# Norms between down projections, weight loads in pieces, and half of the powers of C on GpSimd, in a hybrid encoder layer on eight cores

## The edit

The diff does the following.

- In both FFNs the norms of blocks 2, 3 and 4 are done between the downs of superblock 0: TensorE's part after downs 2, 6 and 10, DVE's after its additions 4, 8 and 12.
- In FFN1's superblock 1 the mixer's first two norms (columns 0 and 512) are done between the downs in the same way. The other three lie between tiles of the u pass. They have squares buffers of their own, so ACT can run ahead. The u pass first takes the 8 tiles of columns 0 to 1023 and then goes block by block, with four PSUM banks in its ring.
- `wd[0]` is loaded in eleven pieces of 256 KB, one behind the weights of each `hp` from 2 on, three behind the last.
- `ssm_d`, `ssm_log_dt`, `b_glu` and the lambdas are loaded as rows; TensorE transposes them together with the other parameters and DVE copies them out.
- `w_in`'s u columns have a buffer of their own, loaded before the last downs. q is loaded at the last down, k after the first u tile and v after GpSimd's share of the powers of C.
- GpSimd's rotations no longer wait for the last norm. ACT's copy of q's tile (2, 0) waits for the rotations.
- The copies `up` are gone (the powers are read in place, backwards, and `cN` is -C). `T0` is cleared by a DMA of zeros.
- The products of C with the powers: quarters 0 and 1 by DVE, 2 and 3 by GpSimd (`pool_s5_out_powers`), which needs what DVE writes first (`first`). TensorE's tables wait for both.
- The S5 gate products stand in every sixth slot. The second load of cached keys no longer waits for the last S5 product.

Several buffers have other places in SBUF for this.

```diff
-                if hp == (5 if f == 1 else 1) and si == 0:
+                if hp >= 2 and si == 0:
                     if f == 2:
                         G["p_mm"].wait_ge(e, (3, 7, 4))
                     else:
                         G["x_tr"].wait_ge(e, (4, 1))
-                    e.dma_start(out=self.wd[0][:, :].rearrange("p (h n) -> p h n", n=512),
-                                in_=wdv[:, :, 0:512]).then_inc(G["d_wdA"].sem, G["d_wdA"].up(f))
+                    g = G["d_wdA"]
+                    for c in (hp - 2,) if hp < 10 else (8, 9, 10):
+                        e.dma_start(out=self.wd[0][:, c * 1024:(c + 1) * 1024].rearrange("p (h n) -> p h n", n=512),
+                                    in_=wdv[:, 2 * c:2 * c + 2, 0:512]).then_inc(g.sem, g.up((f, c)))
+                    g.count[f] = g.n
...
-            if si == 0:
-                for (b, c0, c1) in self.ffn_blocks(1):
-                    self.pe_norm(e, ("f", f, b), c1 - c0)
             G["f_mul"].wait_ge(e, ring[-1])
...
                 m.then_inc(G["f_down"].sem, G["f_down"].up((f, si, half, b, oc)))
+                if si == 0 and n in (2, 6, 10):
+                    nb, n0, n1 = self.ffn_blocks(1)[n // 4]
+                    self.pe_norm(e, ("f", f, nb), n1 - n0)
+                if f == 1 and si == 1 and n in (2, 6):
+                    self.pe_norm(e, ("m", 512 * (n // 4)), 512)
                 for i in self.y_after(f, si, n):
                     self.pe_y(e, i)
...
+                if si == 0:
+                    self.dve_ffn_norm(e, f, n)
+                if f == 1 and si == 1 and n in (4, 8):
+                    self.dve_mix_norm(e, *TB[n // 4 - 1])
                 for i in self.y_after(f, si, n):
                     self.dve_y(e, i)
...
-    def mix_tiles(self):
+    def mix_tiles(self, what):
+        if what == "u":
+            return [(oc, c0, c1) for oc in range(4) for (c0, c1) in TB[:2]] + [(oc, c0, c1) for (c0, c1) in TB[2:] for oc in range(4)]
...
     def pool_mix(self, e):
         G = self.G
+        G["f_up"].wait_ge(e, (1, 1, NHC - 1, 4))
+        self.pool_win(e, 0, 0)
         G["f_down"].wait_ge(e, (1, 1, 1, 4, 7))
-        self.pool_win(e, 0, 0)
         self.pool_win(e, 1, 1)
+        G["m_mm"].wait_ge(e, ("u", 0, 0))
+        self.pool_win(e, 0, 2)
         self.pool_s5_rotations(e)
-        G["m_mm"].wait_ge(e, ("u", 3, 2048))
-        self.pool_win(e, 0, 2)
+        self.pool_s5_out_powers(e)
         G["m_mm"].wait_ge(e, ("q", 3, 2048))
         self.pool_win(e, 1, 3)
...
             m.then_inc(G["m_mm"].sem, G["m_mm"].up((what, oc, c0)))
+            if what == "u" and n in (2, 5, 7):
+                n0, n1 = TB[{2: 2, 5: 3, 7: 4}[n]]
+                self.pe_norm(e, ("m", n0), n1 - n0)
...
+        for n, (oc, c0, c1) in enumerate(self.mix_tiles(what)):
+            if both or self.u_on_act(n):
                 G["m_mm"].wait_ge(e, (what, oc, c0))
+                if what == "q" and oc == 2 and c0 == 0:
+                    G["s_e"].wait_ge(e, "all")
                 e.activation(out=self.mix_dst(what, oc, c0, c1), in_=self.mix_src(what, n, c1 - c0), func=AF.Copy
                              ).then_inc(G["m_put_act"].sem, G["m_put_act"].up((what, oc, c0)))
...
     def pe_mix(self, e):
         G = self.G
+        self.pe_mix_pass(e, "u", 0, 0)
         G["f_res"].wait_ge(e, (1, 1, 4, 7))
-        for (c0, c1) in TB:
-            self.pe_norm(e, ("m", c0), c1 - c0)
         self.pe_s5_c(e)
-        self.pe_mix_pass(e, "u", 0, 0)
+        G["m_put_act"].wait_ge(e, ("u", 3, 2048))
+        G["m_put_dve"].wait_ge(e, ("u", 2, 2048))
         self.pe_mix_pass(e, "q", 1, 1)
-        G["m_put_act"].wait_ge(e, ("u", 3, 2048))
-        G["m_put_dve"].wait_ge(e, ("u", 3, 1536))
         self.pe_mix_pass(e, "k", 0, 2)
...
-        for (c0, c1) in TB:
-            self.act_norm(e, ("m", c0), lambda kc: self.h(kc, c0, c1), c1 - c0)
+        h = lambda c0, c1: lambda kc: self.h(kc, c0, c1)
+        self.act_norm_squares(e, ("m", 1024), h(1024, 1536), 512)
+        self.act_norm_squares(e, ("m", 1536), h(1536, 2048), 512)
+        self.act_norm_rate(e, ("m", 1024), 512)
+        self.act_norm_squares(e, ("m", 2048), h(2048, T), 128)
+        self.act_norm_rate(e, ("m", 1536), 512)
+        self.act_norm_rate(e, ("m", 2048), 128)
...
     def dve_mix(self, e):
         G = self.G
         self.dve_lam(e)
-        G["f_down"].wait_ge(e, (1, 1, 1, 4, 7))
-        for (c0, c1) in TB:
-            self.dve_norm(e, ("m", c0), "g_mix", lambda kc: self.h(kc, c0, c1),
-                          lambda kc: self.fm(self.xnm, kc, c0, c1), c1 - c0)
+        self.dve_mix_u(e, 0, 4)
+        self.dve_mix_norm(e, 1024, 1536)
+        self.dve_mix_u(e, 4, 8)
+        self.dve_mix_norm(e, 1536, 2048)
+        self.dve_mix_u(e, 8, 12)
+        self.dve_mix_norm(e, 2048, T)
+        self.dve_mix_u(e, 12, 20)
         self.dve_s5_c(e)
-        self.dve_mix_pass(e, "u")
         self.dve_s5_tables(e)
...
-        for gs in range(2):
-            src = bass.AP(tensor=W["ssm_log_dt"].tensor, offset=gs, ap=[[0, 64], [2, 16]])
-            e.dma_start(out=self.S("dt")[64 * gs:64 * gs + 64, :], in_=src, allow_slow_non_contiguous=True
-                        ).then_inc(g.sem, g.up(4 + gs))
-        g = G["d_dcol"]
-        for t in range(8):
-            e.dma_start(out=self.dcolB[16 * t:16 * t + 16, :],
-                        in_=W["ssm_d"].rearrange("(g h) -> h g", h=16), allow_slow_non_contiguous=True).then_inc(g.sem, g.up(t))
-        e.dma_start(out=self.bglu[:, 0:4], in_=W["b_glu"].rearrange("(k p) -> p k", p=128),
-                    allow_slow_non_contiguous=True).then_inc(G["d_bglu"].sem, G["d_bglu"].up(0))
+        src = bass.AP(tensor=W["ssm_log_dt"].tensor, offset=0, ap=[[0, 128], [1, 32]])
+        e.dma_start(out=self.dtraw[:, :], in_=src).then_inc(g.sem, g.up(4))
+        src = bass.AP(tensor=W["ssm_d"].tensor, offset=0, ap=[[16, 32], [0, 8], [1, 16]])
+        e.dma_start(out=self.prm[32:64, 0:128].rearrange("p (t c) -> p t c", c=16), in_=src).then_inc(g.sem, g.up(5))
+        e.dma_start(out=self.prm[64:68, 0:128], in_=W["b_glu"].rearrange("(k p) -> k p", p=128)).then_inc(g.sem, g.up(6))
+        for i, nm in enumerate(("lambda_q", "lambda_k")):
+            e.dma_start(out=self.prm[68 + i:69 + i, 0:128], in_=W[nm].rearrange("(o p) -> o p", o=1)).then_inc(g.sem, g.up(7 + i))
...
+        G["d_alibi"].wait_ge(e, "all")
+        zero = bass.AP(tensor=self.alz.tensor, offset=0, ap=[[0, 128], [0, 2], [1, 2048]])
+        e.dma_start(out=self.T0[:, :].rearrange("p (a c) -> p a c", c=2048), in_=zero).then_inc(G["d_t0"].sem, G["d_t0"].up("zero"))
...
-        for k in range(1, 17):
-            for part in range(2):
-                x = e.tensor_copy(out=self.up[:, part * 256 + (k - 1) * 16:part * 256 + k * 16], in_=self.RP(part, k))
-        after(done(x))
...
+        done(e.tensor_scalar(out=self.cN[:, :], in0=self.cT[:, 0:256], scalar1=-1.0, scalar2=None, op0=ALU.mult))
...
+        sx.count["first"] = sx.n
+        for qd in range(2):
+            self.s5_out_powers(e, sx, step, qd, t1, t2)
         sx.count["out"] = sx.n
         G["s_e"].wait_ge(e, "all")
-        e.memset(self.T0[:, :], 0.0).then_inc(G["s_tzero"].sem, G["s_tzero"].up("t0"))
...
+    def s5_out_powers(self, e, sig, step, qd, t1, t2):
+        def done(ins):
+            step[0] += 1
+            ins.then_inc(sig.sem, sig.up(step[0]))
+            return step[0]
+        for part in range(2):
+            i0, ni = 1 + part * 8, 8
+            def c3(ri):
+                return self.raw(self.cN if ri == 2 else self.cT, 0, 128, ri % 2 * 256 + qd * 64, [[16, 4], [0, ni], [1, 16]])
+            def k3(ri):
+                return self.raw(self.rp, 0, 128, ri * 272 + (16 - i0) * 16 + qd * 4, [[1, 4], [-16, ni], [0, 16]])
+            def t3(t):
+                return t[:, 0:64 * ni].rearrange("p (r i h) -> p r i h", i=ni, h=16)
+            def o3(ri):
+                return self.raw(self.Out, 0, 128, ri * 4352 + qd * 4 * 272 + i0 * 16, [[272, 4], [16, ni], [1, 16]])
+            done(e.tensor_tensor(out=t3(t1), in0=c3(0), in1=k3(0), op=ALU.mult))
+            sig.wait_ge(e, done(e.tensor_tensor(out=t3(t2), in0=c3(1), in1=k3(1), op=ALU.mult)))
+            sig.wait_ge(e, done(e.tensor_tensor(out=o3(0), in0=t3(t1), in1=t3(t2), op=ALU.subtract)))
+            done(e.tensor_tensor(out=t3(t1), in0=c3(2), in1=k3(1), op=ALU.mult))
+            sig.wait_ge(e, done(e.tensor_tensor(out=t3(t2), in0=c3(1), in1=k3(0), op=ALU.mult)))
+            sig.wait_ge(e, done(e.tensor_tensor(out=o3(1), in0=t3(t1), in1=t3(t2), op=ALU.subtract)))
+    def pool_s5_out_powers(self, e):
+        G = self.G
+        G["s_c"].wait_ge(e, 0)
+        G["s_x"].wait_ge(e, "first")
+        step = [0]
+        for qd in range(2, 4):
+            self.s5_out_powers(e, G["s_po"], step, qd, self.pt[0], self.pt[1])
+        G["s_po"].count["all"] = G["s_po"].n
...
```

(21 more changed lines are left out.)

173 lines of the change are left out of this document (89 added, 84 removed).

## The program it belongs to

```python
hp = x + 0.5 * swiglu(rmsnorm(x, g_ffn1), w_ffn1_gu, w_ffn1_d)      # D 1024, D_FF 2816
z  = rmsnorm(hp, g_mix) @ w_in                                      # columns u | q | k | v, 512 each
a_bar = exp(lam * dt); b_bar = ((a_bar - 1) / lam) * b              # S5: 32 groups of 16 channels, 64 complex states
h_t = a_bar * h_(t-1) + b_bar u_t;  y = Re(C h_t) + d * u_t
y_ssm = gelu(y) * sigmoid(gelu(y) @ w_glu + b_glu)
y_att = DiffAttn(q, k, v)            # 4 differential heads, ALiBi, chunk mask; streams read 4096 cached rows
h = hp + concat(y_ssm, y_att) @ w_out
h = h + CrossAttn(rmsnorm(h), rmsnorm(mem))
y = rmsnorm(h + 0.5 * swiglu(rmsnorm(h, g_ffn2), w_ffn2_gu, w_ffn2_d), g_final)
```

## The kernel as it stood

| | |
|---|---|
| median of three runs | 2081.32 us (2079.31 to 2084.42) |
| the profiled execution's own time | 2076.61 us |
| its span, slowest core (5) | 2075.0 us |
| spans of cores 0 to 7 | 2052.1, 2059.8, 2050.4, 2061.1, 2062.6, 2075.0, 2066.6, 2063.0 |
| TensorE busy | 1806.1 us, 87% |
| VectorE, ScalarE, GpSimd busy | 784.8, 626.0, 195.1 us |
| granted TensorE clock, mean | 0.931 |

### Profiler output for the unedited kernel

The page is one execution under the profiler, slowest core; times in us unless marked ns, Lnnn a source line. Parts: engine busy times, 40 slices in busy tenths (PEclk is TensorE's granted clock), DMA queues, the critical chain, the costliest instruction groups (busy, mean ns, idle before and its releaser), DMA issues.

```text
span 2075.0 us, 33083 instructions; the slowest of 8 cores (2050.4 to 2075.0 us)
## 1 busy us (share of the span) xinstructions
PE 1806.1 (87%) x11902; PEld 963.6 (46%) x11902; DVE 784.8 (38%) x1853; ACT 626.0 (30%) x1266; POOL 195.1 (9%) x275
## 2 busy tenths in 40 slices
...
GB/s 158 112 53 96 111 27 81 67 77 42 1 42 127 106 3 121 163 187 71 62 104 73 174 20 132 72 21 21 41 33 105 78 121 1 21 62 64 49 82 92
DMA packets 196978, 159.40 MB, mean 77 GB/s; under 512 B 22624, under 2 KB 180480, under 8 KB 196292
## 3 DMA queue, kind: packets, MB, share of 16 engines
...
## 4 chain that ended last, share of the span: by engine, by line
PE 73%; DVE 10%; ACT 6%; issue 4%; DMA 4%; another core or an unknown queue 1%; DVEq 0%; SPq 0%; ACTq 0%; POOL 0%; POOLq 0%
PE pp L707 16%; PE pp L676 15%; PE pp L669 15%; PE pp L1817 6%; PE pp L935 3%; PE pp L2641 3%; PE pp L2230 2%; DVE s5xt L1331 2%; PE pp L2191 2%; PE pp L568 2%; ACT sq L542 2%; DMA wu<-w_ffn_gu 2%; PE pp L830 1%; DMA ktok<-ck 1%
## 5 line engine op out<-in xcount | busy, mean ns | idle before, releaser
L669 PE MATMUL pp<-xn,wg 128*128 128x512 bf16 (+1 forms) x1760 | 365.4, 349 | 37.8 <-DMA wg<-w_ffn_gu 33.4
L676 PE MATMUL pp<-xn,wu 128*128 128x512 bf16 (+1 forms) x1760 | 364.3, 350 | 12.3 <-DMA wu<-w_ffn_gu 12.3
L769 DVE TENSOR_TENSOR h<-pp,sg 128x512 bf16<-128x512 f32 (+1 forms) x220 | 134.6, 612 | 533.0 <-PE pp L676 507.1
L707 PE MATMUL pp<-h,wd 128*128 128x512 bf16 (+1 forms) x1760 | 330.5, 350 | 3.8 <-DVE hT L789 2.0
L727 ACT ACTIVATE sg<-pp 128x512 bf16<-128x512 f32 (+1 forms) x220 | 117.4, 533 | 541.8 <-PE pp L669 534.2
L669 PEld LDWEIGHTS pp<-xn,wg 128*128 128x128 bf16 x1760 | 159.7, 98 | 207.6 <-issue 47.6
L676 PEld LDWEIGHTS pp<-xn,wu 128*128 128x128 bf16 x1760 | 160.2, 98 | 182.2 <-issue 19.6
L707 PEld LDWEIGHTS pp<-h,wd 128*128 128x128 bf16 x1760 | 158.3, 98 | 170.8 <-issue 9.9
L2290 ACT ACTIVATE P<-pp 128x512 bf16<-128x512 f32 (+1 forms) x352 | 183.0, 586 | 68.0 <-PE pp L2191 34.7
L789 DVE SCALAR_TENSOR_TENSOR hT<-pp,hT 128x512 f32<-128x512 f32 (+1 forms) x80 | 48.5, 610 | 230.6 <-PE pp L707 230.6
L542 ACT ACTIVATE sq<-hT 128x512 bf16<-128x512 f32 (+1 forms) x160 | 81.2, 557 | 137.9 <-DVE hT L789 87.2
...
## 6 DMA issues: line engine op xcount, KB each, us to landing
wg<-w_ffn_gu POOLq DMA_DIRECT2D x44, 512.0 KB, 6.1
wu<-w_ffn_gu POOLq DMA_DIRECT2D x44, 512.0 KB, 8.0
...
xstg<-xp SPq DMA_DIRECT2D x16, 512.0 KB, 5.6
ktok<-ck POOLq DMA_DIRECT2D x16, 512.0 KB, 9.1
vtc<-cv POOLq DMA_DIRECT2D x16, 512.0 KB, 6.5
yp<-yst SPq DMA_DIRECT2D x16, 512.0 KB, 2.6
```

The source lines that it names most:

```text
L669: m = e.matmul(pg[:, 0:w], lhsT=gv[:, kc, j * 128:(j + 1) * 128], rhs=self.fm(self.xn, kc, c0 - s0, c1 - s0, nc_), start=kc == 0, stop=kc ...
L676: m = e.matmul(pu[:, 0:w], lhsT=uv[:, kc, j * 128:(j + 1) * 128], rhs=self.fm(self.xn, kc, c0 - s0, c1 - s0, nc_), start=kc == 0, stop=kc ...
L707: m = e.matmul(pt[:, 0:w], lhsT=wv[:, hc, o * 128:(o + 1) * 128], rhs=self.fm(self.h1, hc, c0 - s0, c1 - s0, nc_), start=hc == 0, stop=hc ...
L769: e.tensor_tensor(out=self.fm(self.h1, hc, c0 - s0, c1 - s0, s1 - s0), in0=self.ps[2 * r + 1][:, 0:w], in1=self.sg[r][:, 0:w], op=ALU.mult ...
```

## Timing with the edit

Run time went down by 4.1%.

The changed kernel takes 1996.13 us in the median, the kernel before 2080.32 over the runs of the same comparison; the ratio is 0.9588, 95% interval 0.955 to 0.9626, so by the ratio 86 us less. The profiled execution's span is 1990.9 us, 84.1 less than the 2075.0 of the earlier trace rows. I measured the changed kernel once more beside the last experiments: ratio 0.9635, interval 0.9588 to 0.9682. The two intervals overlap; what a single ratio says is good to some 0.5%.

The account below looks back on a forecast made before the run. TensorE, busy 87% of the span, was taken as the bound, with the slowest core setting the time. Terms 35 + 10 + 20.6 + 5 + 1 = 71.6 took 2076.6 to 2005.0; forecast set at 2008 us, range 1988 to 2030.

Parts of the forecast that it names:

- Late weights: FFN1's first gate and up passes: wd in pieces and loads as rows end TensorE's weight waits; slowest core gains 35 us.
- B: Rival: only one of two causes of late weights goes, or pieces add lateness; 16 instead of 35, 2027 us; chance 0.12.
- FFN norms: Both FFNs, superblock 0: norms between the downs replace a stretch without products; saves 5 us each, 10 in all.
- Moved mixer norms: FFN1's last downs: two mixer norms placed between them add two times 5.5, a cost of 11 us.
- T0 to kv: From FFN1's last down (T0) to the first kv product: a shorter DVE chain, 149.5 instead of 181.1 us, 31.6 earlier.
- my bound for undisturbed norms: Start of DVE's mixer chain: with big norms at 5.4 each and the u pass at its best, it ends at T0 + 39.
- The net of the mixer: Mixer: kv starting 31.6 us earlier, less 11 for the norms moved between FFN1's downs, gives 20.6 us.
- The split of the powers: Powers of C, 24 operations each on DVE and GpSimd: 37 to 38 us against 35 on DVE alone, nothing gained.
- The price of a pair: Powers of C: one DVE and one GpSimd operation, taking turns, together cost 1.24 + 0.3 us.
- GLU spacing: Attention: GLU products every sixth slot halve the delay of DVE copies TensorE waits for; 5 us, bounds 0 and 10.
- The earlier ktok load: Attention's cached-key load issued earlier: saves 1 us, bounds 0 and 2, since DMA is saturated there.
- Rival A: Mixer: DVE and GpSimd turns cost nothing, or rotations finish early; 41 instead of 20.6, 1988 us; chance 0.12.

Follow-up runs that it names:

- e9: Changed kernel with wd[0] loaded in one piece and ssm_log_dt, ssm_d and b_glu loaded element by element again; ratio to the kernel before 0.9766.
- e2: Changed kernel with wd[0] loaded in one piece again, small loads still as rows; ratio to the kernel before 0.9633.
- e4: Changed kernel with wd[0] in one piece and ssm_d's eight element-wise loads back; ratio to the kernel before 0.9665.
- b1: Kernel before with only wd[0] cut into eleven pieces, all element-wise loads kept; ratio to the kernel before 0.9894.
- e8: Changed kernel with the norms of blocks 2 to 4 back before the downs in both FFNs; ratio to the kernel before 0.9636.
- e5: Changed kernel with FFN1 superblock 1's downs reordered (half 1 first) so GpSimd's rotations start before FFN1's end; ratio to the kernel before 0.9566.
- e10: Changed kernel with early rotations, all powers of C on DVE and the narrow block's half-0 downs before the wide ones; ratio to the kernel before 0.9597.
- e1: Changed kernel with all 48 operations of the powers of C on DVE, none on GpSimd; ratio to the kernel before 0.9562.
- e7: Changed kernel with the S5 gate products in every third slot again; ratio to the kernel before 0.9621.

## Review

### Why the prediction was right, and where its steps were off

- **Late weights, 35 for the slowest core.** The mechanism was right (e9, e2, e4 and b1), and so was the reasoning by core: core 5 got back 47.6 us where I had 45, core 7 23.1 where I had 20 and, with the slow groups, 23. What one of the two loads does alone I had put at half (B, 16 of 35); mending either takes about two thirds.
- **FFN norms, 5 each.** 4.7 and 4.5 in the medians, 5.6 and 5.7 in the means of the cores; e8 gives 8.5 and 10.8 for both.
- **Moved mixer norms, +11.** Superblock 1 grew by 9.0 in the median, 10.3 on core 5. No run undoes this move.
- **T0 to kv, 31.6.** Here the term was too small: 37.1 in the median, 39.9 on core 5 (181.3 to 141.4). The step that was off is the start of DVE's chain: it had C's copies done at T0 + 39.0 on core 1, where I had 47.4. Of these 8.4, 4.5 are the two wide norms, which I took at 7.4 and 9 and which take 5.54 and 6.40 beside GpSimd's narrow operations. 1.3 are their earlier start, T0 + 10.3 instead of 11.6. The last 2.7 lie behind them: the narrow norm took 3.38 instead of 2.2, but beside TensorE's tiles, where I had added it to them, and the transposes took 1.04 instead of 2. That my bound for undisturbed norms is T0 + 39 as well is luck: the norms were disturbed. bb and X took 44.8 on core 1 (43.5), the powers 36.5 (37 to 38), from the table copies to kv 21.9 (19.5). The net of the mixer is 28 to 30 us, not 20.6. That GpSimd's rotations stretch bb and X is shown by e5 and e10; the rest of this term, the norms' new places and the dropped copies and memset, no run undoes, and it is read from the traces alone.
- **The split of the powers gives nothing.** So it is: 36.5 with it, 35 without, and the stretch is 2.2 shorter in e1. The price of a pair was right by two errors: the earlier trace rows give 1.17 for a GpSimd operation in the mean of four products and two subtractions, not 1.24, and the part of DVE on top of it is 0.38 us, not 0.3. The Trainium skill, "SBUF — State Buffer", section "Who interferes with whom", has the shared ports as an exclusive lock; the trace agrees that one engine waits for the other (0.69 becomes 1.40 to 1.59 on DVE), though a pair takes 1.55 and not the full 1.86.
- **GLU spacing, 5.** 4 to 5 by e7's and the changed kernel's waits. **The earlier ktok load, 1**: its wait fell from 3.9 to 15.2 us over the cores to 0.4 to 10.8, in the mean from 8.4 to 4.8, so 3.6; it differs so much between runs of kernels that share this code (e1: 0 to 8.4, e2: 6.2 to 12.4) that this is not settled.

The sum of the slowest core is 84.1 instead of 71.6, and it follows by core 7, as the forecast had it: 12.0 that core 5 lay above it, 23.1 in the first pass, 12.2 in the two transitions of the FFNs, 39.8 less 10.7 in the mixer, 9.2 from the last kv to FFN2 and 1.2 elsewhere make 86.8 down to core 7's 1988.2, and core 1 is 2.7 slower. Of the 12.5 above the forecast 8.5 are the mixer, 3.2 the stretch behind kv, 2.2 the transitions and 1.3 the rest, less the 2.7. The signs I had named fit in the main: no late weights, a pair of powers at 1.55, norms of 4.65 between the downs. But kv came at T0 + 143.2 instead of 150, GpSimd's last power at T0 + 122.2 instead of 130, and the wait for the tables was 13.91 instead of 18, mostly by the earlier start of the chain. Rival A (1988) had the size of the end nearly right and the mechanism wrong: the turns do cost, only less beside small operations.
